# Turning the shares of the last head pair with a diagonal matrix of their scales

## What was changed

For the last pair the scaling of the shares is left out. VectorE instead multiplies the 65 by 65 identity with the reciprocals, row by row, and writes the result to a new tile. The turn of these shares is a matrix product with this diagonal matrix as its moving operand, where the other pairs use a transpose with the identity. The new tile has two slots, and its writing waits for the turn that read the same slot before.

```diff
@@ -447,6 +447,7 @@
         eps = sb("eps", [P, 1])
         top = sb("top", [P, 1])
         low = sb("low", [P, 2, 8])
+        scales = sb("scales", [P, 2 * NR])
         ARENA = 14592
         arena = sb("arena", [P, ARENA])
         ps = ctx.enter_context(nc.psum_tensor("ps", [P, 8, 512], F32))
@@ -963,6 +964,15 @@
                       for c, w, g, at in ((0, P, 1, K1_AT + P * r), (P, P, 1, K1_OWN + NEAR_AT[r // 2]),
                                           (2 * P, 2 * P, 2, K2_AT + RUN_AT[r]))]
             return first, second
+
+        def last_scale(slot):
+
+            return scales[0:NR, NR * slot:NR * slot + NR]
+
+        def turn(pe, out, x, p, slot):
+            if p == PAIRS - 1:
+                return pe.matmul(out, x, last_scale(slot), start=True, stop=True)
+            return pe.transpose(out, x, ident[0:NR, 0:NR])
 
         def mixer_a_pe(pe):
             begun = set()
@@ -1096,15 +1106,15 @@
                         if olds:
                             pe.wait_ge(pt_old_out, olds)
                         for b, c in enumerate(BLOCKS):
-                            pe.transpose(ps[:, BT, NR * b:NR * b + NR], s[:, c:c + P], ident[0:NR, 0:NR])
+                            turn(pe, ps[:, BT, NR * b:NR * b + NR], s[:, c:c + P], p, tile_no(p, r, h) % 2)
                         if outputs:
                             pe.wait_ge(o_out, outputs)
-                        mm = pe.transpose(ps[0:12, BO, SMALL_AT:OLD_AT], s[:, REST:REST + 12], ident[0:NR, 0:NR])
+                        mm = turn(pe, ps[0:12, BO, SMALL_AT:OLD_AT], s[:, REST:REST + 12], p, tile_no(p, r, h) % 2)
                     else:
 
                         for g in range(NG):
-                            mm = pe.transpose(ps[:, BO, OLD_AT + NR * g:OLD_AT + NR * g + NR], s_old[:, h, P * g:P * g + P],
-                                              ident[0:NR, 0:NR])
+                            mm = turn(pe, ps[:, BO, OLD_AT + NR * g:OLD_AT + NR * g + NR],
+                                      s_old[:, h, P * g:P * g + P], p, tile_no(p, r, h) % 2)
                     mm.then_inc(turned, 1)
                 elif kind == "pv":
                     r = step[2]
@@ -1275,6 +1285,13 @@
                         v.wait_ge(den_step, n - 1)
                     v.reciprocal(m[:, 5:6], m[:, 3:4]).then_inc(den_step, 1)
                     v.wait_ge(den_step, n)
+                    if p == PAIRS - 1:
+
+                        before = EXPS[tile_no(p, r, h) - 2]
+                        v.wait_ge(turned, TURNED.index(("tr",) + before[1:]) + 1)
+                        v.tensor_scalar(last_scale(slot), ident[0:NR, 0:NR], m[:, 5:6], None, ALU.mult) \
+                            .then_inc(scaled, 1 + (r == 3))
+                        continue
                     s = s_all[:, slot, :]
                     v.tensor_scalar(s, s, m[:, 5:6], None, ALU.mult).then_inc(scaled, 1)
                     if r == 3:
```

## What the kernel has to compute

```python
def softmax_lse(s):
    m = jnp.max(s, axis=-1, keepdims=True)
    e = jnp.exp(s - m)
    den = jnp.sum(e, axis=-1, keepdims=True)
    return e / den, (m + jnp.log(den))[..., 0]
...
    p, lse = softmax_lse(s)
    o = jnp.einsum('nbgrqk,nbkgd->nbqgrd', p.astype(v.dtype), vb)
...
    wts = jax.nn.softmax(jnp.stack(lses, axis=0), axis=0)
    o = jnp.einsum('gnthd,gnth->nthd', jnp.stack(outs, axis=0), wts.astype(outs[0].dtype))
    return o.reshape(n, T, A_HEADS * HEAD_DIM) @ w_out, rows
```

## Where the time went without the edit

| | us |
|---|---|
| time, median of 3 runs | 910.03 (907.27 to 913.94) |
| the profiled execution's own time | 911.39 |
| its span, slowest core (core 5) | 909.6 |
| spans of the eight cores | 892.0 to 909.6 |
| TensorE products busy | 863.1 (95%) |
| VectorE busy | 437.1 (48%) |
| ScalarE busy | 399.1 (44%) |
| GpSimd busy | 124.8 (14%) |

### Profiler output for the unedited kernel

One profiled execution on the slowest core, in us unless ns is written; L12 is line 12 of the kernel. 1 busy time (PEld: TensorE's weight loads), 2 busy tenths in 40 slices (PEclk: granted clock), 3 DMA queues, 4 the chain that ended last, 5 costly groups with the idle time before them and its releaser, 6 DMA issues.

```text
span 909.6 us, 18387 instructions; the slowest of 8 cores (892.0 to 909.6 us)
## 1 busy us (share of the span) xinstructions
PE 863.1 (95%) x7369; PEld 807.7 (89%) x7369; DVE 437.1 (48%) x1109; ACT 399.1 (44%) x973; POOL 124.8 (14%) x103
## 2 busy tenths in 40 slices
PE   6789999999999999998877999999999899999998
PEld 5679999988988999987677999999999667999998
DVE  0580054564555102555446888887535645344410
ACT  4530254565566114663435666665424533233300
POOL 1430244232244104320020000000000000000000
PEclk9889999999999999999778999999999858999999
DMA  8440274242344305320064556657639910698820
GB/s 240 126 140 2 66 211 120 86 125 57 93 125 117 90 1 152 111 65 15 2 181 146 157 176 182 186 183 230 190 116 268 320 67 3 224 300 288 292 90 15
DMA packets 41342, 126.39 MB, mean 139 GB/s; under 512 B 5495, under 2 KB 12945, under 8 KB 39754
## 3 DMA queue, kind: packets, MB, share of 16 engines
q1 hardware_dynamic: 39050, 112.51, 40.5%
q10 hardware_dynamic: 2112, 12.19, 4.8%
q0 software_dynamic: 96, 0.52, 0.4%
HBM read 121.16 MB, written 15.69 MB: 150 GB/s over the span
## 4 chain that ended last, share of the span: by engine, by line
PE 86%; ACT 4%; DVE 3%; DMA 3%; issue 2%; POOL 1%; ACTq 0%; SPq 0%; DVEq 0%
PE ps L575 16%; PE ps L576 16%; PE ps L577 15%; PE ps L1502 9%; PE ps L1029 5%; PE ps L1526 4%; DMA w_raw<-in_weights 2%; PE ps L1127 2%; PE ps L1803 2%; PE ps L2007 2%; PE ps L1770 2%; PE ps L1071 2%; PE ps L656 2%; PE ps L1075 2%; PE ps L1099 2%
## 5 line engine op out<-in xcount | busy, mean ns | idle before, releaser
L575 PE MATMUL ps<-xh,w_hi 128*128 128x260 f32 (+3 forms) x720 | 212.4, 295 | 2.3 <-ACT arena L1164 2.3
L576 PE MATMUL ps<-xl,w_hi 128*128 128x260 f32 (+3 forms) x720 | 204.5, 284 | 0.0
L577 PE MATMUL ps<-xh,w_lo 128*128 128x260 f32 (+3 forms) x720 | 204.2, 284 | 0.0
L575 PEld LDWEIGHTS ps<-xh,w_hi 128*128 128x128 f32 x720 | 136.5, 190 | 4.7 <-ACT arena L1164 3.4
L576 PEld LDWEIGHTS ps<-xl,w_hi 128*128 128x128 f32 x720 | 136.6, 190 | 1.0
L577 PEld LDWEIGHTS ps<-xh,w_lo 128*128 128x128 f32 x720 | 136.5, 190 | 0.0
L570 POOL TENSOR_TENSOR w_lo<-w_raw,w_hi 128x1024 fp32r<-128x1024 f32 x25 | 62.6, 2508 | 177.8 <-ACT w_hi L566 177.8
L566 ACT CAST w_hi<-w_raw 128x1024 fp32r<-128x1024 f32 x61 | 63.3, 1042 | 27.1 <-DMA w_raw<-in_weights 17.3
L576 PE MATMUL ps<-xl,w_more 128*128 128x260 f32 (+1 forms) x224 | 63.5, 283 | 0.0
L575 PE MATMUL ps<-xh,w_more 128*128 128x260 f32 (+1 forms) x224 | 63.4, 283 | 0.0
L577 PE MATMUL ps<-xh,w_more 128*128 128x260 f32 (+1 forms) x224 | 63.3, 282 | 0.0
(11 more groups left out here) (201 smaller groups left out, 1932.7 us busy)
## 6 DMA issues: line engine op xcount, KB each, us to landing
w_raw<-in_weights SPq DMA_DIRECT2D x75, 512.0 KB, 4.3
late_f<-in_weights SPq DMA_DIRECT2D x64, 512.0 KB, 5.1
arena<-in_weights SPq DMA_DIRECT2D x51, 512.0 KB, 4.0
out_cache<-in_cache ACTq DMA_DIRECT2D x23, 356.0 KB, 4.1
arena<-in_x SPq DMA_DIRECT2D x8, 256.0 KB, 13.2
out_v_a<-arena SPq DMA_DIRECT2D x2, 1024.0 KB
out_cache<-in_cache ACTq DMA_DIRECT2D x7, 292.0 KB, 3.6
arena<-in_cache SPq DMA_DIRECT2D x24, 64.0 KB, 2.9
```

The source lines that it names most:

```text
L575: pe.matmul(out, w[0], x[0], start=first, stop=False)
L576: pe.matmul(out, w[0], x[1], start=False, stop=False)
L577: return pe.matmul(out, w[1], x[0], start=False, stop=last)
```

## On the chip

New time over old: 1.0164, so slower.

The kernel after takes 925.13 us (median of 4 runs, 924.10 to 934.82), the kernel before on the same chip 911.99 us (4 runs, 907.27 to 916.80). The ratio is 1.0164, 95% interval 1.0122 to 1.0206; the quotient of the two medians is 1.0144. The change costs 13 to 15 us.

What follows compares the result with a forecast made beforehand. No engine was taken as full: steps wait alternately for VectorE's scaling and TensorE. Scaling steps nothing, TensorE steps +1.6, tile before last +1.2, last tile -3.0 and +1.2: total +1.0 us, so 910.5 us, range 906 to 914.5.

Steps and rivals of the forecast that it cites:

- doubling says +0.66: Turn of the last pair's shares: seven transposes in 0.66 us become 14 f32 product instructions, taken as +0.5 us a turn.
- +1.2 in the sample's two tiles: Turns of the last two head tiles, at the lower clock with the three old blocks: each +1.2 us longer.
- A step that waits for the scaling: Steps where TensorE's turn waits for VectorE's scaling: -0.45 us of scaling and +0.5 us of turn, together nothing.
- one that waits for TensorE: Steps whose turn follows values times shares, scaling hidden and TensorE the bound: about +0.4 us each.
- four ordinary steps of the second kind: Steps bound by TensorE in the last pair's stage, counted as four at about +0.4 us each: +1.6 us.
- The scaling in the loop: VectorE's 0.69 us scaling per tile replaced by a 65 by 65 product estimated at 0.24 us: 0.45 us less.
- The last tile, where the scaling beside GpSimd goes: Last head tile: the turn waited until 459.83 for old shares' scaling, may start near 456.8: -3.0 us, before +1.2 for itself.
- The clock may change a little either way.: TensorE's clock: a small change in either direction, with no size given.
- It passes to the end.: The stage's total of +1.0 us reaches the kernel's end, as the chain after the stage is mostly TensorE's.

## Review

### Why the prediction was wrong

The prediction said 910.5 us, at most 914.5, and gave 94% to a change within 1%. The kernel takes 925.13 us, 1.64% more than before.

**The main cause.** The last head pair's shares, 65 queries by 908 keys in a head tile, are turned in eight blocks, seven 128 keys wide and one of 12. As transposes the eight took 0.72 us; as f32 products with the diagonal matrix they take 1.99 us, in 16 instructions of 120 ns (the next work starts after 1.92). At the lower clock, with the three blocks of old shares, 22 instructions take 5.05 us where 11 transposes took 1.45. "The stage" is the stretch of the last pair, from the filler products ahead of its first scores to its last output cast. On the slowest core it grew by 11.6 us, and from turn to turn 10.2 of them are the longer turns, less what the scaling gives back. The same kernel with transposes in place of the products, and the shares unscaled, has this stage in 40.4 us at the median of the cores; with the products it takes 56.3. With VectorE's scaling kept and only the products put in, the stage goes from 48.8 to 67.7 us.

**The step that failed** was "14 instructions ... doubling says +0.66, but that span holds the end of the last, and I take +0.5". Two instructions for a block was right (the sum left out the small eighth block, so there are 16), the price of one was not: 120 ns in place of 71. The term is +1.27 us a turn, and, at the lower clock with the old blocks, +3.6 us in place of +1.2 in the sample's two tiles. A kernel that issues every transpose twice, and so has the doubled count and no product, takes 1.02 us a turn: the prediction priced that kernel. The wider term reached every step. A step that waits for the scaling was forecast to stay as it is and became 0.84 us longer; one that waits for TensorE was forecast +0.4 us and became 1.27 longer. The sum also had four ordinary steps of the second kind, where the profile has two, behind values times shares.

Why an instruction of the product costs 120 ns stays open. The other f32 product of the same profile, values times shares, has a stationary operand 64 wide and takes 40 ns an instruction (32 in 1.30 us); even twice that would be 80. In the turn after, the weight loads fill 1.81 of 1.99 us, but they also filled 0.52 of the 0.66 us of seven transposes before, so these rows do not show that the load is what sets the price, and no run varied the width.

The Trainium skill, "TensorE: Matmul & The Clock Gate", Terms, says of the transpose mode that it is four times faster for FP32. The trace agrees nearly: a block costs 240 ns as a product (two instructions) and 64 to 71 ns as a transpose, 3.4 to 3.8 times less.

**The scaling in the loop, forecast -0.45 us a step.** Right. With transposes and nothing scaled the steps that held it went from 3.40 to 2.95 us and the others stayed at 3.92. The new 65 by 65 operation takes 0.25 us, forecast 0.24.

**The last tile, where the scaling beside GpSimd goes, forecast -3.0 us.** Right: from the reciprocal to the turn it took 3.46 us before and 0.55 after, -2.9. The scaling of the old shares, 0.41 us alone and 2.60 beside GpSimd's subtraction, is gone. The Trainium skill, "SBUF — State Buffer", section "SBUF: two separate sides", says that VectorE in a two-port mode and GpSimd hold a shared port pair for a whole instruction, and the other blocks. The trace agrees: VectorE's operation ended at 459.77 us, 0.2 us behind the first of GpSimd's two subtractions (2.40 us from 457.16). That the operation ran in such a mode is not shown.

**"The clock may change a little either way."** Too small for some cores. The same instructions took 53.3 us on a core with a granted clock of 0.90 in the stage and 65.4 us on one with 0.68, and the time is that of the slowest core. Before, all turns outside the sample's tiles ran at the full clock; after, three of 48 ran at the lower (3.57 us). With ten filler products ahead of each tile's scores in place of six, all 48 ran at the full clock, and the longest stage was 60.9 us. At an equal clock of 0.89 to 0.90 the stage splits so: 45.8 us before; -5.4 for the scaling gone (40.4, transposes and nothing scaled); +4.6 for twice the instructions at a transpose's rate (45.0); +8.3 for the dearer instruction (53.3). That is +7.5 for the products less the scaling. On top comes the clock: 3 us at the median of the cores both before (48.8) and after (56.3), and on the worst core 3.4 before and 12 after. How much of the time's 13 to 15 us is the clock was not isolated: the kernel with more filler measured a ratio of 1.0130 (1.0011 to 1.0249), which includes the change's 1.0164.

**"It passes to the end."** Right for the loss: on the slowest core 11.6 of the 13.6 us between the spans are in the stage, and 0.4 behind it. For a gain it did not hold so well: the stage of the kernel with transposes and no scaling is 8.4 us shorter at the median, the time only about 4 us (ratio 0.9954, 0.9894 to 1.0014).

### What to carry to other kernels

A transpose on TensorE and an f32 product of the same shape are not one price: moving a scale factor into a turn trades a one-pass instruction for two dearer ones, here 240 ns for 64 to 71 per block of 65 by 128, so 1.27 us a turn to save 0.45 us or nothing. Price a new product from a row with the same width of stationary operand, type and clock; where there is none, keep the range wide, as f32 products took 40 ns an instruction in one shape here and 120 in another. Check too in which steps the operation that goes was waited for at all. In a stage that leans on filler products to hold the clock, read the clock on every core after a change, since the slowest core sets the time.

### What the runs showed of the hardware

Longer TensorE work did not hold the clock in the last pair's stage. The kernel with 16 transposes a turn (and nothing scaled) had a granted clock of 0.89 to 0.93 there, the one with 16 instructions of f32 product a turn 0.68 to 0.90, and with VectorE's scaling besides 0.65 to 0.75; TensorE was busy for about 38.6, 47.5 to 60.3 and 55.3 to 62.7 us. The Trainium skill, "TensorE: Matmul & The Clock Gate", "Part 4: PE-mode transpose", says that transposes do not count as busy for the clock in the way that other work does; these runs do not show the narrow f32 products holding it better, rather the reverse. What is shown is the order of the kernels, from one profiled execution of each; why is not.

The two levels of the clock, 2.4 and 1.2 GHz, are plain in one group: the 16 instructions of a turn take 1.99 us at the higher and 3.57 at the lower.
